# Convolution inputs as 64-row products with quarter strips, placed behind the attention, and a gap between the rows of the common weight tiles

**Trace summary.** How to read it: one execution, slowest core, us unless ns; L and a number is a source line. 1 busy time by engine, 2 the same in 40 slices (tenths; PEclk the granted TensorE clock), 3 DMA queues, 4 the chain that set the end, 5 groups by cost and what they waited for, 6 DMA issues and landing times.

```text
span 703.0 us, 6355 instructions; the slowest of 8 cores (698.3 to 703.0 us)
## 1 busy us (share of the span) xinstructions
PE 612.2 (87%) x2696; PEld 231.1 (33%) x2696; DVE 121.4 (17%) x193; ACT 76.3 (11%) x135; POOL 150.1 (21%) x203
## 2 busy tenths in 40 slices
PE   1776999999999999999999999999987868866675
PEld 0222332333243345334444444333324213211121
DVE  3010331001112000000000001400792751000000
ACT  1030200000200170001130211100000001000000
POOL 5205000001392010600111002970464250000000
PEclk9998999999999999999999999999999999899999
DMA  8999999999999999999998789999999999999995
GB/s 262 339 343 344 330 322 346 348 342 340 318 347 340 344 343 324 276 337 345 345 341 272 268 263 312 345 342 346 343 331 333 344 349 344 331 338 347 343 345 202
DMA packets 32236, 229.79 MB, mean 327 GB/s; under 512 B 4016, under 2 KB 4160, under 8 KB 4688
## 3 DMA queue, kind: packets, MB, share of 16 engines
q1 hardware_dynamic: 31104, 226.86, 95.0%
q10 hardware_dynamic: 896, 0.93, 0.7%
q0 software_dynamic: 208, 1.60, 0.7%
HBM read 229.10 MB, written 0.27 MB: 326 GB/s over the span
## 4 chain that ended last, share of the span: by engine, by line
PE 59%; DMA 35%; DVE 4%; POOL 1%; issue 1%; SPq 1%; POOLq 0%
DMA raw<-in_stream 32%; PE acc L574 25%; PE acc L552 22%; DMA raw<-in_w_out 3%; DVE own_w L1221 2%; PE side L683 2%; PE side L646 2%; PE acc L563 2%; PE side L674 1%; PE acc L559 1%; PE side L736 1%; PE acc L759 1%; POOL own_z L1444 0%; POOL own_t L1445 0%; DVE ys L1231 0%
## 5 line engine op out<-in xcount | busy, mean ns | idle before, releaser
L552 PE MATMUL acc<-raw,xs_prm 128*64 128x512 f32 x960 | 231.6, 609 | 30.8 <-DMA raw<-in_stream 24.7
L552 PEld LDWEIGHTS acc<-raw,xs_prm 128*64 128x64 f32 x960 | 60.2, 137 | 170.2 <-issue 118.6
L574 PE MATMUL acc<-raw,x_own 128*128 128x512 f32 x224 | 113.1, 616 | 0.0
L574 PE MATMUL acc<-raw,m_cols 128*128 128x512 f32 x128 | 61.1, 621 | 10.0 <-DMA raw<-in_stream 10.0
L574 PEld LDWEIGHTS acc<-raw,x_own 128*128 128x128 f32 x224 | 39.6, 191 | 57.7 <-issue 57.2
L574 PEld LDWEIGHTS acc<-raw,m_cols 128*128 128x128 f32 x128 | 23.8, 196 | 46.8 <-issue 42.2
L574 PE MATMUL acc<-raw,x_lo 128*128 128x512 f32 x64 | 34.0, 613 | 1.4 <-DMA raw<-in_stream 1.4
L416 POOL TENSOR_SCALAR stat<-stat 128x2 f32<-128x2 f32 (+2 forms) x5 | 1.0, 196 | 143.8 <-DVE stat L1135 106.5
L1342 POOL TENSOR_TENSOR tab<-decay,cosines 128x512 f32<-128x512 f32 x4 | 5.1, 1264 | 93.2 <-PE side L674 65.3
L1221 DVE TENSOR_TENSOR_SCAN own_w<-ssm_par,own_z 128x64 f32<-128x64 f32 x64 | 24.5, 456 | 0.0
L552 PE MATMUL acc<-raw,y_ssm 128*64 128x512 f32 x64 | 15.5, 604 | 9.0 <-DMA raw<-in_stream 9.0
(11 more groups left out here) (275 smaller groups left out, 469.3 us busy)
## 6 DMA issues: line engine op xcount, KB each, us to landing
raw<-in_stream SPq DMA_DIRECT2D x204, 1024.0 KB, 19.5
raw<-in_w_out SPq DMA_DIRECT2D x8, 1024.0 KB, 23.2
mem_rows<-in_mem SPq DMA_DIRECT2D x1, 2048.0 KB, 19.0
x_rest<-in_x_rest_t SPq DMA_DIRECT2D x1, 1536.0 KB, 28.0
bc<-in_ssm_bc POOLq DMA_DIRECT2D x1, 1536.0 KB, 11.9
xs_prm<-in_x_own_t SPq DMA_DIRECT2D x1, 600.0 KB, 6.7
bias<-line_dram ACTq DMA_DIRECT2D x2, 256.0 KB, 7.0
x_res<-in_x_own ACTq DMA_DIRECT2D x1, 256.0 KB, 9.7
```

Of the source, the lines that this page charges most:

```text
L552: last = pe.matmul(acc[half[h], g.banks[0], :], y[:, i, :], w[h], start=first, stop=final and not g.gate)
L574: last = pe.matmul(acc[:, b, :], a, w[k], start=kt == 0, stop=kt == g.kts - 1)
```

**Old kernel.**

| What | Value |
|---|---|
| Time, median of 3 runs | 715.14 us (712.40 to 715.63) |
| Profiled execution, span of the slowest core | 703.0 us (cores 698.3 to 703.0) |
| Granted TensorE clock, means of the cores | 0.985 to 0.990 |
| PE / PE weight load / DVE / ACT / POOL busy | 612.2 / 231.1 / 121.4 / 76.3 / 150.1 us |
| DMA | 229.79 MB, mean 327 GB/s |
| Chain that ended last | PE 59%, DMA 35%, DVE 4%, POOL 1%, issue 1% |

**Task.**

```python
xn = rmsnorm(x, norm_g); memn = rmsnorm(mem, mem_norm_g)
(s_u, s_z, c_h, c_b, c_c, c_z, a_q, a_k, a_v, a_z, m_q, m_z) = split(xn @ w_in)
y_ssm  = ssm_branch(s_u, ...) * silu(s_z)      # diagonal complex scan over all 256 rows, then GLU
y_conv = conv_branch(c_h, c_b, c_c, conv_w) * silu(c_z)
y_att  = swa_branch(a_q, a_k, a_v, ...) * silu(a_z)   # window of two chunks of 64
y_mem  = mem_branch(m_q, memn, w_mem_kv, ...) * silu(m_z)
merged = sum(sigmoid(xn @ w_merge[b] + b_merge[b]) * (y_b @ w_branch[b]) for b in four branches)
x = x + merged @ w_out

def conv_branch(h, bg, cg, conv_w):            # three taps, causal, one filter per channel
    v = cg * h
    return bg * causal_conv(v, conv_w)
```

**Change tried.**

1. ch and cc become groups of kind "ahead": 16 units each instead of two groups of 8 "one" units each. A unit makes the two products of the 64 own rows, and four products of the 32 rows ahead of them (x_own columns 32 to 63) with 256 weight columns each, into four strips of 32 partitions of PSUM bank 0.
2. They leave the beats and join the light list, behind gate CONV and behind gate SSM 0. km keeps "hllll", u gets "wlllll", akv gets "mll". The order of several light groups changes.
3. The convolution's transposes shrink from eight to six plus those of cb. A ScalarE copy assembles columns with two leading rows, and the convolution moves behind the second scan. Step lengths of attention and scan change by a tile or two; the memory products of PM are every second tile.
4. Each row of the common weight tiles in DRAM gets 1024 unread float32 behind it, so rows start 12288 bytes apart instead of 8192. The per-core in_w_out tiles stay packed.

```diff
+GAP = 1024
-        self.kind = {"u": "two", "km": "two", "akv": "one", "ch": "one", "cc": "one", "vm": "heads"}.get(name, "own")
+        self.kind = {"u": "two", "km": "two", "akv": "one", "ch": "ahead", "cc": "ahead", "vm": "heads"}.get(name, "own")
...
-HEAVY = [(n, j) for n in ("km", "u") for j in range(2)]
-MIDDLE = [("akv", 0), ("ch", 0), ("cc", 0), ("ch", 1), ("cc", 1)]
+HEAVY = [("km", 0), ("km", 1)]
+WIDE = [("u", 0), ("u", 1)]
+MIDDLE = [("akv", 0)]
 LIGHT = [(n, 0) for n in ("mq", "mz", "cb", "cz", "aq", "az", "sz")]
-LIGHT += [(f"gate{MEM}", 0), (f"gate{MEM}", 1), ("vm", 0), (f"gate{CONV}", 0), (f"branch{MEM}", 0), (f"branch{MEM}", 1)]
-LIGHT += [(f"gate{CONV}", 1), (f"gate{ATT}", 0), (f"gate{ATT}", 1), (f"branch{ATT}", 0), (f"branch{ATT}", 1)]
-LIGHT += [(f"branch{CONV}", 0), (f"branch{CONV}", 1), (f"gate{SSM}", 0), ("ga", 0), ("gb", 0), (f"gate{SSM}", 1)]
+LIGHT += [(f"gate{MEM}", 0), (f"gate{MEM}", 1), (f"gate{ATT}", 0), ("vm", 0), (f"gate{ATT}", 1)]
+LIGHT += [(f"branch{MEM}", 0), (f"branch{MEM}", 1), (f"gate{CONV}", 0), (f"gate{CONV}", 1)]
+LIGHT += [("ch", 0), (f"branch{ATT}", 0), (f"branch{ATT}", 1), (f"gate{SSM}", 0), ("cc", 0)]
+LIGHT += [("ga", 0), ("gb", 0), (f"gate{SSM}", 1), (f"branch{CONV}", 0), (f"branch{CONV}", 1)]
 LIGHT += [(f"branch{SSM}", 0), (f"branch{SSM}", 1), ("out", 0)]
...
 HEAVY_BEAT = "hllll"
-MIDDLE_BEAT = "mlmll"
+WIDE_BEAT = "wlllll"
+MIDDLE_BEAT = "mll"
...
-    stream = dram("in_stream", (shared, P, UNITS * UC))
+    stream = dram("in_stream", (shared, P, UNITS * UC + GAP))
...
+        PM_STEPS = range(PM_AT, PM_AT + 2 * WT, 2)
...
-        HIST_AT = [U_TR + 4 + 6 * b for b in range(4)]
+        HIST_AT = [U_TR + 2 + 5 * b for b in range(4)]
...
-        SW_P = SW_QK + 8
+        SW_P = SW_QK + 7
         SW_PV = SW_P + 3
-        SW_Y = SW_PV + 4
-        BU_STEPS = 6
-        SCAN_STEPS = 6
+        SW_Y = SW_PV + 3
+        BU_STEPS = 4
+        SCAN_STEPS = 5
...
+        CV_AT = max(GELU_AT + 2, end("cc") + 3)
...
-                src = stream[t] if t < shared else w_out[t - shared]
+                src = stream[t, :, 0:UNITS * UC] if t < shared else w_out[t - shared]
...
+                elif g.kind == "ahead":
+                    q = (g.name == "cc") * SC
+                    for part in (("own", "lead") if i % 2 == 0 else ("lead", "own")):
+                        if part == "own":
+                            for h in range(HALVES):
+                                last = pe.matmul(acc[half[h], g.banks[0], :], xs[:, i, :], w[h], start=first, stop=final)
+                        else:
+                            for s in range(STRIPS):
+                                c = s % 2 * SC
+                                last = pe.matmul(acc[s * LEAD:(s + 1) * LEAD, A_BANK, q:q + SC],
+                                                 x_own[:, i, CHUNK - LEAD:CHUNK], w[s // 2][:, c:c + SC],
+                                                 start=first, stop=final)
...
-                    for f in range(WT):
-                        pe.transpose(side_flat[:, f * P:(f + 1) * P], v_rows[:, f * P:(f + 1) * P], ident)
-                    cv_pe.inc(rows_to_columns(cb[:, :], acc[:, Y_BANK]), "tr")
+                    rows_to_columns(v_rows[:, :], side[:, 0])
+                    for k in range(2):
+                        last = pe.transpose(side[:, 1, k * P:(k + 1) * P], v_lead[:, k * P:(k + 1) * P], ident)
+                    cv_pe.inc(last, "v")
+                    cv_pe.inc(rows_to_columns(cb[:, :], acc[:, Y_BANK]), "cb")
...
+    stream = np.concatenate([stream, np.zeros((*stream.shape[:2], GAP), np.float32)], 2)
```

More of the change, by code:

```diff
@@ L35 @@
 HIST = L // CHUNK - 1
+CONV_PAD = 2
 REST = HIST * CHUNK
@@ L109 @@
 HEAVY_BEAT = "hllll"
-MIDDLE_BEAT = "mlmll"
+WIDE_BEAT = "wlllll"
+MIDDLE_BEAT = "mll"
 BANKS = 4
 Y_BANK = 1
+A_BANK = 0
+LEAD = 32
+STRIPS = P // LEAD
+SC = W // STRIPS
 GATES = 4
@@ L118, in plan @@
     parts = lambda names: [(g, i) for g in (Group(*n) for n in names) for i in range(g.units)]
-    heavy, middle, light = parts(HEAVY), parts(MIDDLE), parts(LIGHT)
-    beats = "l" * FIRST + HEAVY_BEAT * len(heavy) + MIDDLE_BEAT * (len(middle) // 2)
+    heavy, wide, middle, light = parts(HEAVY), parts(WIDE), parts(MIDDLE), parts(LIGHT)
+    beats = "l" * FIRST + HEAVY_BEAT * len(heavy) + WIDE_BEAT * len(wide) + MIDDLE_BEAT * len(middle)
     beats += "l" * (len(light) - beats.count("l"))
-    stream = [dict(h=heavy, m=middle, l=light)[b].pop(0) for b in beats]
-    mixed = beats.rindex("m")
-    groups, owner, turn = [], {}, 0
+    stream = [dict(h=heavy, w=wide, m=middle, l=light)[b].pop(0) for b in beats]
+    groups, owner, turn, ahead = [], {}, 0, 2
     for t, (g, i) in enumerate(stream):
@@ L134, in plan @@
             else:
-                g.banks = [(2, 3)[turn % 2] if t < mixed else (2, 3, 0)[turn % 3]]
+                g.banks = [(2, 3)[turn % 2] if ahead else (2, 3, 0)[turn % 3]]
                 turn += 1
+                if g.kind == "ahead":
+                    g.banks.append(A_BANK)
+                    ahead -= 1
             g.before = list({id(owner[b]): owner[b] for b in g.banks if b in owner}.values())
@@ L250, in hybrid_block @@
         cz = ry("cz", 2, [P, GC])
-        conv_t = ry("conv_t", 2, [P, WT, CHUNK])
         h_glu = ry("h_glu", 2, [P, WT, CHUNK])
@@ L260, in hybrid_block @@
         sz = ry("sz", 12, [P, GC])
-        v_rows = ry("v_rows", 14, [P, W])
+        v_rows = ry("v_rows", 14, [P, GC])
+        v_lead = ry("v_lead", 16, [P, SC])
         rb = ry("rb", 14, [BUCKETS, HEADS])
@@ L280, in hybrid_block @@
         bc = r1("bc", 0, [P, 6 * W // 2])
+        v_cols = r1("v_cols", 0, [P, WT, CONV_PAD + CHUNK])
+        conv_t = r1("conv_t", 4, [P, WT, CHUNK])
         ys = r1("ys", 12, [P, WT, CHUNK])
@@ L381, in hybrid_block @@
         sw_pe = Steps(sem("sw_pe"), [("q", 1), ("k", 1), ("qk", 1), ("p", 1), ("pv", 1), ("y", 1)])
-        cv_act = Steps(sem("cv_act"), [("cols", 1)])
+        cv_act = Steps(sem("cv_act"), [("v", 2), ("cols", 1)])
         cv_dve = Steps(sem("cv_dve"), [("bz", 1), ("acc", 5), ("y", 1)])
-        cv_pe = Steps(sem("cv_pe"), [("tr", 1)])
+        cv_pe = Steps(sem("cv_pe"), [("v", 1), ("cb", 1)])
         sp_pool = Steps(sem("sp_pool"), [("dt", EXP_STEPS), ("lrdt", 1), ("frac", 10), ("den", 3)])
@@ L394, in hybrid_block @@
         hs_dve = Steps(sem("hs_dve"), [("s", 2)])
-        ss_pe = Steps(sem("ss_pe"), [("bu0", 1), ("y0", 1), ("bu1", 1), ("y1", 1)])
+        ss_pe = Steps(sem("ss_pe"), [("bu0", 1), ("bu1", 1), ("y0", 1), ("y1", 1)])
         ss_dve = Steps(sem("ss_dve"), [(f"{w}{r}", n) for r in range(2) for w, n in (("rot", 4), ("scan", 32), ("x", 2))])
@@ L463, in hybrid_block @@
         SW_QK = SW_Q + 3
-        SW_P = SW_QK + 8
+        SW_P = SW_QK + 7
         SW_PV = SW_P + 3
-        SW_Y = SW_PV + 4
-        BU_STEPS = 6
-        SCAN_STEPS = 6
-        BU_AT, ROT_AT, SCAN_AT, X_AT, Y_AT = [SW_PV + 3], [], [], [], []
+        SW_Y = SW_PV + 3
+        BU_STEPS = 4
+        SCAN_STEPS = 5
+        BU_AT, ROT_AT, SCAN_AT, X_AT, Y_AT = [SW_PV + 2], [], [], [], []
         for _r in range(2):
             if _r:
-                BU_AT.append(max(ROT_AT[0] + 4, CV_AT + 5))
-            ROT_AT.append(max(BU_AT[_r] + BU_STEPS + 1, Y_AT[0] + 3 if _r else 0))
-            SCAN_AT.append(ROT_AT[_r] + 4)
+                BU_AT.append(ROT_AT[0] + 4)
+            ROT_AT.append(max(BU_AT[_r] + BU_STEPS, Y_AT[0] + 2 if _r else 0))
+            SCAN_AT.append(ROT_AT[_r] + 3)
             X_AT.append(SCAN_AT[_r] + SCAN_STEPS)
-            Y_AT.append(X_AT[_r] + 2 + _r)
-            CV_AT = max(ROT_AT[0] + 4, end("cc", 1) + 4, SW_Y + 3)
-        assert CV_AT + 5 <= Y_AT[0] + 1
+            Y_AT.append(X_AT[_r] + 2)
         GELU_AT = Y_AT[1] + 3
-        assert PM_AT + WT + 3 <= start("vm"), (PM_AT, start("vm"))
-        assert MA_Y + 2 <= start(f"branch{MEM}") and SW_Y + 3 <= start(f"branch{ATT}")
-        assert CV_AT + 6 <= start(f"branch{CONV}")
+        CV_AT = max(GELU_AT + 2, end("cc") + 3)
+        assert PM_STEPS[-1] + 4 <= start("vm"), (PM_STEPS, start("vm"))
+        assert MA_Y + 2 <= start(f"branch{MEM}") and SW_Y + 3 <= start(f"branch{ATT}"), (SW_Y, start(f"branch{ATT}"))
+        assert CV_AT + 6 <= start(f"branch{CONV}"), (CV_AT, start(f"branch{CONV}"))
         assert GELU_AT + 3 <= start("ga"), (GELU_AT, start("ga"))
+        assert CV_AT < end("gb") + 2
         LAST = TILES + 6
@@ L528, in operands_ready @@
                     pe.wait_ge(*mt_act.after("cols", i // WT))
-                elif g.name in ("u", "akv", "ch") and i == 0:
+                elif g.name in ("u", "akv", "ch", "cc") and i == 0:
                     pe.wait_ge(*xr_dve.after("x"))
@@ L638, in steps @@
                     ma_pe.inc(last, "p")
-                if PM_AT <= t < PM_AT + WT:
-                    b = t - PM_AT
+                if t in PM_STEPS:
+                    b = PM_STEPS.index(t)
```

(55 more changed lines are left out.)

**Outcome.** The kernel now needs 1.5% less time.

| Kernel, on the chip of the first comparison | Median | Range |
|---|---|---|
| before | 715.38 us | 712.4 to 718.41 |
| changed | 704.54 us | 704.23 to 704.72 |

The ratio is 0.9854 with a 95% interval of 0.9816 to 0.9892: 1.5% faster, where 2.4% (698 us) was forecast. Executions in which the cores of one die were held back, one of the changed kernel here, are left out of the range, of the ratio and of the times of all experiments.

The account below looks back on a forecast made before the run. The prediction took the weight stream to bound nearly everything, with TensorE holding it up in places. Recovering 12.7 us and 3.3 us, 16 us in all, with row spacing at zero, it forecast 698 us, range 686 to 709.

Parts of the forecast that it names:

- TensorE is overloaded from 360 to 440 us, and filling the hollow gives 12.7 us: From 360 to 440 us, TensorE full: 80 us at 286 instead of 340 GB/s lose 12.7 us, which should return.
- An ahead unit (64 own rows, and 32 rows ahead of them in four strips) costs 1.04 us plus 0.49 to 0.98 us: Moved ch and cc units: 1.5 to 2.0 us each on TensorE, spread over tiles where it had idle time.
- the 1 to 17 us that were stated: Whole kernel: TensorE's total falls by 1 to 17 us, but what counts is where it falls.
- The u units one in six recover 3.3 us at 290 us: Slice at about 290 us: sparser u units lighten it; 17.6 us at 276 GB/s lose 3.3 us, which should return.
- The row spacing gives zero, and at worst 25 us are lost to a lower rate: Weight stream: zero, plus or minus several us; strongest rival 327 GB/s, 25 us more, 724 us; slower 0.07.
- The scan's shorter steps may cause a stall, which is absorbed: In the scan: shorter steps may give a stall, absorbed by slack from eight prefetched tiles; no size given.
- the sum: Both slow stretches, 12.7 us around 400 us and 3.3 us at 290 us, come back: 16 us in all.

Follow-up runs that it names:

- a variant with the wider spacing on the same chip: Every quarter product of ch and cc issued twice, against the changed kernel: 692.37 to 694.77 us, ratio 0.9834 to the kernel before.
- the four kernels without the hollow: Changed kernel (ratio 0.9854), kernel before with half of ch and cc products (0.9876), changed kernel with quarter products twice (0.9834), with u units dense (692.7, 694.41 us).

**Why the prediction was right in its mechanism and too large in its gain.**

Runs were made on three chips: the comparison of both kernels on the first, the packed rows, the spacing alone and the products left out on the second, the doubled quarter products and the dense u units on the third. The kernel reads 229.8 MB of weights and other inputs per core, and the stream of loads sets the time unless TensorE falls so far behind that all eight prefetch buffers are full. The kernel before did so between 360 and 440 us: the wide convolution units (ch and cc, four instructions of 0.52 us for each 0.5 MB) met the history tables and the attention, the transfers fell to 286 GB/s, and the DMA engines were busy 0.82 and 0.90 of the time (a hollow: they wait because TensorE has not yet freed a buffer). **The main cause of the gain is that this work left that stretch.** Leaving out half of the ch and cc products of the kernel before, with order, loads and all the rest untouched, brought the stretch back to 339 and 336 GB/s and measured a ratio of 0.9876 (0.9813 to 0.994), 8.4 us. The changed kernel gained 12.8 us on the same chip, in one execution, and a ratio of 0.9854 (715.4 to 704.5 us) in the comparison. Its transfers from 120 to 150 MB, the part of the stream around that stretch, take 88.6 us instead of 99.5, 10.9 us less (mean of the cores).

Point by point:

- *TensorE is overloaded from 360 to 440 us, and filling the hollow gives 12.7 us.* Right in cause, a little large: 10.9 us as the mean of the cores, and 12.2 us against core 7 (100.8 us), whose rates the 12.7 were taken from. Behind the attention the form of the units does not matter: with every product of the 32 rows ahead issued twice, 13.8 us more of TensorE work, the ratio was 0.9834 (0.9809 to 0.9858). TensorE has that time to spare there. Whether the cheaper form would have been enough in the old place was not tried.
- *An ahead unit (64 own rows, and 32 rows ahead of them in four strips) costs 1.04 us plus 0.49 to 0.98 us.* The instructions of the strips take 17.1/256 = 0.067 us busy each while one lasts 0.385 us, eight of them 0.53 us, near the bound for four strips of 32 columns that run together. The Trainium skill says the same in "TensorEngine Tiling (Array Packing)", Key Properties: tiles operate independently and their matmuls can run in parallel. By that rule, the trace agrees, with its 0.067 us against the 0.12 us of instructions of the same columns that run two at a time. TensorE's total fell by 17.6 us (612.2 to 594.6), just over the 1 to 17 us that were stated.
- *The u units one in six recover 3.3 us at 290 us.* The slice recovered (276 to 335 GB/s; 2.4 us between 90 and 120 MB), but the reason was only in part this one. With the u units one in five again and the rest of the change in place, the transfers between 90 and 120 MB took 90.4 us, between the 91.6 us before and the 89.2 us of the change; the kernel took 692.7 and 694.4 us, no more than a variant with the wider spacing on the same chip (692.4 to 694.8). And the slice was no pure hollow: on the core that the prediction read, the DMA engines were busy 0.99 of the time at 276 GB/s, while two loads of 256 KB from ScalarE's queue held 14.2% of their time. The change moved these loads from 285 to 304 us, where the cores still lose 1.3 us (320 instead of 342 GB/s). Why the window around them was slower before, 285 GB/s as a mean, is in part open; the memory branch's products, which now come over twice the tiles (37 to 58 us), are a candidate that was not isolated.
- *The row spacing gives zero, and at worst 25 us are lost to a lower rate.* Zero was right. The changed kernel with packed rows measured 0.9839 (0.978 to 0.9898), and the spacing alone, in the kernel before, 706.2 us in one execution beside 704.6 to 709.1 us; the interval leaves room for some 4 us either way. The Trainium skill, in "DMA: Bandwidth & Descriptors", Latency and other measured facts, tells of slow copies where rows are a large power of two apart, from 512 KiB up, and advises a few KiB of padding or contiguous tiles. The rows here are 8 KiB apart and make a contiguous tile, and padding them brought nothing that the runs show; rows 512 KiB apart occur in no run here.
- *The scan's shorter steps may cause a stall, which is absorbed.* Absorbed, yes; a new stall hardly shows. TensorE waited 1.1 us for GpSimd's product in the scan (first chip), where it had waited 4.0 us, and 4.7 us in the execution at 693.3 us, whose stream held 339 GB/s from 480 to 560 us.

The step that failed is the sum: 16 us against 10.8 measured (12.8 on the second chip, 11 to 12 for the two variants on the third). From 715.1 us the 16 lead to 699.1 us; 698 was stated. It took both slow stretches by their whole depth below 340 GB/s (12.7 + 3.3) and let all others stay as they were. The transfers show 10.9 + 2.4 us recovered and 3.2 us given back in the rest, 10.1 us net. Over the last 79.5 MB the changed kernel holds 79.5/235.8, or 337 GB/s, where the kernel before held 341. Why it is less is open: each of the four kernels without the hollow is 1.3 to 2.6 us slower there. What was read off core 7 also overstated the mean: 12.2 against 10.9 us at the hollow.

The comparison of the two first profiles misled in the other direction. They show 703.0 and 702.6 us, most likely because they come from chips of different speed: the changed kernel's 8 KB packet takes 388.0 ns on one chip and 383.8 ns on another, and its time is 704.5 and 693.3 us. The chip of the profile before is not on record, but its 384.4 ns are those of the faster one.

**What to carry to other kernels.**

When a kernel streams its weights, look for the slices in which the rate falls while TensorE is full and the DMA engines are not, and move work out of them; what the work costs where it lands is free as long as the stream is not slowed there, so a cheaper form of it need not pay. Where the rate falls while the DMA engines stay busy, look first for other transfers in that window: they keep their price where they move. Value a hollow against the rate that the kernel holds over a long stretch, as a mean of the cores, not against its best window on one core. Before explaining a difference of 1 or 2% in the rate between two profiles, run both kernels on one chip.

**What the runs showed of the hardware.**

- Between chips the rate of the same program's transfers differs by about 1%: the mean 8 KB packet took 388.0 ns on one and 383.8 ns on another, and both kernels were 1.3 to 1.6% apart.
- In the windows shown of the kernels whose stream TensorE no longer held up, eight cores together moved 327 to 346 GB/s each, over 40 to 80 us. The Trainium skill puts the share of a core at about 358 GB/s when both cores of a memory domain stream ("HBM Reference", Specifications); the traces stay below that in every window shown.
- Two loads of 256 KB from another queue, 0.52 MB in 160 packets, held about 14% of the 16 DMA engines' time for 20 us, and the core's rate was 312 GB/s in the changed kernel and 276 in the kernel before, with the engines busy 0.99 of the time in both.
- In one execution a lower clock of TensorE did not slow the stream. In the changed kernel's execution at 693.3 us, the granted clock of the core shown is 1.00, which is 2.4 GHz, from 140 to 480 us, a mean of 0.89 from 480 to 560 us with TensorE busy 71 of 80 us, and a mean of 0.81, between the two levels, in the 80 us behind, with TensorE busy 69 us. Its stream held 339 and 341 GB/s:

```profile
480.00:560.00 80.00, 71.04 (x600) 25.52 (x598) 48.95 (x82) 3.36 (x6) 39.85 (x23) 0.89 0.99 339
560.00:640.00 80.00, 69.34 (x298) 19.61 (x290) 7.84 (x12) 3.10 (x6) 0.00 (x0) 0.81 1.00 341
```
